# The last modulation tiles and the output form of an adaLN trunk layer on eight cores

### What is the reference?

```python
c_act = silu(c)                                    # (1, 1024)
mod = (c_act @ w_mod + b_mod).reshape(1, 6, 1024)  # six vectors: shift1, scale1, gate1, shift2, scale2, gate2
h = modulate(rmsnorm(x, g_mix), shift1, scale1)
z = h @ w_in                                       # three branches and their gates
...
x = x + gate1 * (merged @ w_o)
h = modulate(rmsnorm(x, g_ffn), shift2, scale2)
a, b = h @ w_13                                    # 2816 columns each
x = x + gate2 * ((silu(a) * b) @ w_2)
return rmsnorm(x, g_final)                         # x * rsqrt(mean(x*x) + 1e-6) * g_final, all float32
```

### Which lines change?

The third of the last four `w_mod` tiles is stored untransposed and multiplied by TensorE with `c` in columns (eight products of one output column); ScalarE adds its bias. The fourth tile arrives in two transfers of 256 KB and is summed in two steps. Biases of the tiles that VectorE sums lie in a column beside the weights, with a 1 beside `c_act`. `x2` is written twice, side by side, so that the token products have 128 rows and the root exists for 64 tokens twice. TensorE turns `x2` by multiplying with a diagonal of the final gains: the output then lies with 2 x 64 tokens on 128 partitions and 512 channels along the row. ScalarE scales and stores one 256-column half, VectorE scales the other and SyncE stores it. The turning of the first 512 channels comes inside the last block of `w_2`, and GpSimd forms the diagonal gains (128 x 1024) ahead of that.

```diff
-        c_act = sb("c_act", [P, D])
+        c_one = sb("c_one", [P, D + 2])
+        c_cols = sb("c_cols", [P, KD])
+        c_act = c_one[:, 0:D]
+        gain = sb("gain", [P, KD, P])
...
-        x2 = sb("x2", [P, KD, OWN])
         whole = sb("whole", [P, WHOLE, TOK])
-        res = merged
+        out_rows = sig[:, 0:2, :, :].rearrange("p a k t -> p (a k t)")
+        x2_twice = sig[:, 2:6, :, :].rearrange("p a (k n) t -> p (a k) n t", n=2)
+        x2 = x2_twice[:, :, 0, :]
...
+        turned = [ps[4], ps[5]]
+        gate_col = ps[3][:, 0:1]
...
-            i = k % KS
-            return raw[:, slab_of[kind, b, k] % RING, i * NB:(i + rows) * NB]
+            n = slab_of[kind, b, k]
+            i = k - slabs[n][2]
+            return raw[:, n % RING, i * NB:(i + rows) * NB]
+
+        last_slots = [slab_of["mod", LAST_MOD, KP * i] % RING for i in range(MOD_TILES)]
+        assert last_slots == list(range(last_slots[0], last_slots[0] + MOD_TILES))
...
-                sp.dma_start(raw[:, n % RING, k % KS * NB:(k % KS + rows) * NB], src).then_inc(s_land[n % RING], 16)
-            for q in range(2):
-                sp.wait_ge(s_out, q + 1)
-                at_q = slice(q * KW, (q + 1) * KW)
-                sp.dma_start(d["out"][:, at_q, :], res[:, at_q, :]).then_inc(s_store, 16)
+                if n < len(slabs) - 1:
+                    sp.dma_start(raw[:, n % RING, 0:rows * NB], src).then_inc(s_land[n % RING], 16)
+            sp.dma_start(raw[:, n % RING, 0:NB], src[:, 0:NB]).then_inc(s_land[n % RING], 16)
+            sp.dma_start(raw[:, n % RING, NB:D], src[:, NB:D]).then_inc(s_last, 16)
+            sp.wait_ge(s_out_dve, 1)
+            sp.dma_start(d["out"][:, HALF:NB], out_rows[:, HALF:NB]).then_inc(s_store, 16)
             sp.wait_ge(s_store, 32)
...
+            nc.gpsimd.memset(c_one[:, D:D + 2], 1.0).then_inc(s_fill, 1)
...
+            nc.gpsimd.tensor_tensor(gain[:, :, :], ident_root[:, :].unsqueeze(1).broadcast_to([P, KD, P]),
+                                    cols(vec[:, V_GFIN:V_GFIN + KD], P), ALU.mult).then_inc(s_gain, 1)
             nc.gpsimd.memset(whole[:, :, OWN:TOK], 0.0).then_inc(s_wfill, 1)
             pool.wait_ge(s_g, B_DOWN - B_UP)
             nc.gpsimd.tensor_copy(whole[:, :, 0:OWN], hidden[:, (B_DOWN - 1 - B_UP) % 2, :, :]).then_inc(s_wrow, 1)
-            root(2, OWN)
+            root(2, TOK)
...
+            act.wait_ge(s_early, 16)
+            nc.scalar.activation(c_cols[:, :], vec[:, V_C:V_C + KD], ACT.Silu).then_inc(s_c_cols, 1)
...
+            f = MOD_TILES * LAST_MOD + 2
+            act.wait_ge(s_pe_gate, 1)
+            nc.scalar.activation(mod_sum[:, f:f + 1], gate_col, ACT.Identity, bias=vec[:, V_BMOD + f:V_BMOD + f + 1])\
+                .then_inc(s_act_gate, 1)
+            act.wait_ge(s_turned, 2)
+            act.wait_ge(s_root, 3)
+            nc.scalar.activation(out_rows[:, 0:HALF], turned[0][:, 0:HALF], ACT.Copy, scale=rstd[:, 0:1])\
+                .then_inc(s_out_act, 1)
+            act.wait_ge(s_out_act, 1)
+            act.dma_start(d["out"][:, 0:HALF], out_rows[:, 0:HALF]).then_inc(s_store, 16)
...
-                    w = weight("mod", j, 2 * i, 2)
+                    w, c_in = weight("mod", j, 2 * i, 2), c_act
+                    if j == LAST_MOD:
+
+                        w, c_in = raw[:, last_slots[i], 0:D + 1], c_one[:, 0:D + 1]
 
                     nc.vector.scalar_tensor_tensor(out=w, in0=w, scalar=1.0,
-                                                   in1=c_act[:, :], op0=ALU.mult, op1=ALU.mult,
+                                                   in1=c_in[:, :], op0=ALU.mult, op1=ALU.mult,
                                                    accum_out=mod_sum[:, f:f + 1]).then_inc(s_mod, 1)
...
-                nc.vector.scalar_tensor_tensor(out=diag[0:n, 0:n], in0=gram[0:n, 0:n], scalar=D * EPS,
-                                               in1=ident[0:n, 0:n], op0=ALU.add, op1=ALU.mult,
-                                               accum_out=sq_sum[0:n, :]).then_inc(s_sq, 1)
+                at_diagonal = stack if i == 2 else ident
+                m = TOK if i == 2 else n
+                nc.vector.scalar_tensor_tensor(out=diag[0:m, 0:n], in0=gram[0:m, 0:n], scalar=D * EPS,
+                                               in1=at_diagonal[0:m, 0:n], op0=ALU.add, op1=ALU.mult,
+                                               accum_out=sq_sum[0:m, :]).then_inc(s_sq, 1)
...
+            def biases_beside_weights():
+
+                at_last = slice(last_slots[0], last_slots[0] + MOD_TILES)
+                nc.vector.tensor_copy(raw[:, at_last, D:D + 1], vec[:, V_BMOD + MOD_TILES * LAST_MOD:V_BMOD + 6 * KD]
+                                      .unsqueeze(2)).then_inc(s_biased, 1)
+
+            def gated_last(*ks):
+
+                for k in ks:
+                    nc.vector.scalar_tensor_tensor(out=x2_twice[:, k, :, :],
+                                                   in0=twice(tiles(comb[(B_END - 1) % 2][:, 0:256])[:, k - KW, :]),
+                                                   scalar=mod_sum[:, 5 * KD + k:5 * KD + k + 1], in1=twice(x1[:, k, :]),
+                                                   op0=ALU.mult, op1=ALU.add).then_inc(s_x2, 1)
+
+            def last_tile_by_halves():
+
+                f, slot = 6 * KD - 1, last_slots[MOD_TILES - 1]
+                dve.wait_ge(*landed("mod", LAST_MOD, KD - KP))
+                w = raw[:, slot, 0:NB]
+                nc.vector.scalar_tensor_tensor(out=w, in0=w, scalar=1.0, in1=c_one[:, 0:NB], op0=ALU.mult, op1=ALU.mult,
+                                               accum_out=raw[:, slot, D + 1:D + 2]).then_inc(s_mod, 1)
+                dve.wait_ge(s_mod, f)
+                dve.wait_ge(s_last, 16)
+                w = raw[:, slot, NB:D + 2]
+                nc.vector.scalar_tensor_tensor(out=w, in0=w, scalar=1.0, in1=c_one[:, NB:D + 2], op0=ALU.mult, op1=ALU.mult,
+                                               accum_out=mod_sum[:, f:f + 1]).then_inc(s_mod, 1)
+                dve.wait_ge(s_mod, f + 1)
+
             def residual(b, gate, src, dst, done):
 
                 q = (b - B_WO) % 2 if b < B_UP else b - B_DOWN
                 dve.wait_ge(s_comb, b + 1)
                 for i in range(KW):
                     k = q * KW + i
-                    ins = nc.vector.scalar_tensor_tensor(out=dst[:, k, :], in0=tiles(comb[b % 2][:, 0:256])[:, i, :],
-                                                         scalar=modc[:, gate, k:k + 1], in1=src[:, k, :],
+                    f = tiles(comb[b % 2][:, 0:256])[:, i, :]
+                    at_k, f, x = (dst[:, k, :], f, src[:, k, :]) if b < B_UP else \
+                                 (dst[:, k, :, :], twice(f), twice(src[:, k, :]))
+                    ins = nc.vector.scalar_tensor_tensor(out=at_k, in0=f, scalar=modc[:, gate, k:k + 1], in1=x,
                                                          op0=ALU.mult, op1=ALU.add)
                     ins.then_inc(done, 1)
...
-            def out_weighted(k0, k1):
-
-                link(nc.vector.tensor_tensor(res[:, k0:k1, :], x2[:, k0:k1, :],
-                                             cols(vec[:, V_GFIN + k0:V_GFIN + k1]), ALU.mult))
...
+            todo[B_END - 1, 1] = [(biases_beside_weights,)]
...
-            mod_tiles(LAST_MOD)
-            mod_columns(5, KW, KD)
-            take(B_END - 1)
-            out_weighted(KW, KD)
+            dve.wait_ge(s_fill, 3)
+            dve.wait_ge(s_biased, 1)
+            mod_tiles(LAST_MOD, 0, 2)
+            dve.wait_ge(s_mod, MOD_TILES * LAST_MOD + 2)
+            dve.wait_ge(s_comb, B_END)
+            gated_last(KW, KW + 1)
+            last_tile_by_halves()
+            gated_last(KD - 1)
+            dve.wait_ge(s_act_gate, 1)
+            gated_last(KD - 2)
             square_sums(2, OWN)
-            out_weighted(0, KW)
-            for q in range(2):
-                at_q = slice(q * KW, (q + 1) * KW)
-                nc.vector.tensor_tensor(res[:, at_q, :], res[:, at_q, :], rooted(2, OWN, KW), ALU.mult).then_inc(s_out, 1)
+            dve.wait_ge(s_turned, 2)
+            dve.wait_ge(s_root, 3)
+            nc.vector.tensor_scalar(out_rows[:, HALF:NB], turned[1][:, 0:HALF], rstd[:, 0:1], None, ALU.mult)\
+                .then_inc(s_out_dve, 1)
...
+            def token_product_last(k, done, n):
+
+                pe.wait_ge(done, n)
+                ins = nc.tensor.matmul(gram[:, 0:OWN], x2_twice[:, k, :, :].rearrange("p n t -> p (n t)"), x2[:, k, :],
+                                       start=k == 0, stop=k == KD - 2)
+                if k == KD - 2:
+                    ins.then_inc(s_gram, 1)
+
+            def turn(q):
+
+                pe.wait_ge(s_gain, 1)
+                for i in range(KW):
+                    k = q * KW + i
+                    ins = nc.tensor.matmul(turned[i // 2][q * OWN:(q + 1) * OWN, i % 2 * P:(i % 2 + 1) * P],
```

(65 more changed lines are left out.)

### What does the profiler show before the change?

One profiled execution on the slowest core, in us unless ns is written; L12 is line 12 of the kernel. 1 busy time (PEld: TensorE's weight loads), 2 busy tenths in 40 slices (PEclk: granted clock), 3 DMA queues, 4 the chain that ended last, 5 costly groups with the idle time before them and its releaser, 6 DMA issues.

```text
span 299.4 us, 2694 instructions; the slowest of 8 cores (297.9 to 299.4 us)
## 1 busy us (share of the span) xinstructions
PE 214.7 (72%) x870; PEld 146.1 (49%) x870; DVE 225.5 (75%) x316; ACT 148.8 (50%) x194; POOL 18.1 (6%) x29
## 2 busy tenths in 40 slices
PE   5220098596998755479886529559999999889874
PEld 1220045244454344367665428447877777545543
DVE  0667617639069497988877697988999999798875
ACT  3000326051150418368885433743999998776720
POOL 2010000000003001020004000210000000010000
PEclk9985559599599995869999957956999999999999
DMA  7999999999999999999999999999999999999971
GB/s 191 306 322 352 340 332 344 341 340 341 351 347 326 322 337 329 351 342 345 347 336 347 349 345 324 321 336 339 348 346 336 344 338 329 339 334 316 327 263 35
DMA packets 14848, 97.00 MB, mean 324 GB/s; under 512 B 1649, under 2 KB 1905, under 8 KB 4210
## 3 DMA queue, kind: packets, MB, share of 16 engines
q1 hardware_dynamic: 14832, 96.82, 96.1%
q10 hardware_dynamic: 2, 0.01, 0.0%
HBM read 96.56 MB, written 0.26 MB: 323 GB/s over the span
## 4 chain that ended last, share of the span: by engine, by line
DMA 48%; DVE 26%; PE 17%; ACT 3%; issue 2%; SPq 1%; POOL 1%; ACTq 0%; DVEq 0%
DMA raw<-in_w_in 18%; DVE w_lo L513 15%; DMA raw<-in_w_mod 11%; DMA raw<-in_w_p 10%; DMA raw<-in_w 9%; PE bank L774 8%; PE bank L738 7%; DVE raw L476 5%; PE bank L799 2%; ACT w_hi L390 1%; POOL rstd L346 1%; SPq L310 1%; ACT h L380 1%; DVE g_hl L610 1%; DVE part L588 1%
## 5 line engine op out<-in xcount | busy, mean ns | idle before, releaser
L513 DVE TENSOR_TENSOR w_lo<-raw,w_hi 128x1024 fp32r<-128x1024 f32 x117 | 140.9, 1237 | 42.3 <-ACT w_hi L390 41.9
L390 ACT ACTIVATE w_hi<-raw 128x1024 fp32r<-128x1024 f32 x117 | 120.3, 1053 | 79.3 <-DMA raw<-in_w_in 58.2
L774 PE MATMUL bank<-w_hi,h_hl 128*128 128x512 f32 x168 | 77.0, 458 | 26.1 <-DVE w_lo L513 22.8
L774 PE MATMUL bank<-w_lo,h_hl 128*128 128x512 f32 x168 | 71.6, 426 | 0.0
L476 DVE SCALAR_TENSOR_TENSOR raw<-raw,c_act 128x1024 f32<-128x1024 f32 x48 | 57.4, 1236 | 12.3 <-DMA raw<-in_w_mod 11.9
L774 PEld LDWEIGHTS bank<-w_hi,h_hl 128*128 128x128 f32 x168 | 35.0, 209 | 43.3 <-issue 25.4
L738 PE MATMUL bank<-raw,h 128*128 128x512 f32 x64 | 36.8, 739 | 25.8 <-ACT h L380 18.2
L774 PEld LDWEIGHTS bank<-w_lo,h_hl 128*128 128x128 f32 x168 | 35.2, 209 | 6.6 <-issue 0.5
L738 PEld LDWEIGHTS bank<-raw,h 128*128 128x128 f32 x64 | 14.8, 240 | 45.5 <-issue 39.6
L799 PEld LDWEIGHTS bank<-stack,halves 128*128 128x128 f32 x232 | 29.9, 192 | 6.8 <-ACT halves L406 4.9
L799 PE MATMUL bank<-stack,halves 128*128 128x64 f32 x232 | 29.7, 271 | 1.9 <-ACT halves L406 1.7
(11 more groups left out here) (109 smaller groups left out, 122.1 us busy)
## 6 DMA issues: line engine op xcount, KB each, us to landing
raw<-in_w SPq DMA_DIRECT2D x27, 1024.0 KB, 21.3
raw<-in_w_in SPq DMA_DIRECT2D x24, 1024.0 KB, 30.3
raw<-in_w_mod SPq DMA_DIRECT2D x22, 1024.0 KB, 28.0
raw<-in_w_p SPq DMA_DIRECT2D x6, 1024.0 KB, 30.1
raw<-in_w SPq DMA_DIRECT2D x12, 512.0 KB, 9.5
raw<-in_w_o SPq DMA_DIRECT2D x4, 1024.0 KB, 30.2
raw<-in_w_mod SPq DMA_DIRECT2D x4, 512.0 KB, 10.0
early<-in_early SPq DMA_DIRECT2D x1, 721.0 KB, 11.5
```

The costliest lines, as they stand in the source:

```text
L390: nc.scalar.activation(w_hi[:, (p - 1) % SPLIT_RING, 0:rows * NB], weight("split", b, k, rows), ACT.Copy)\
L513: nc.vector.tensor_tensor(w_lo[:, at_i, 0:rows * NB], weight("split", b, k, rows), w_hi[:, at_i, 0:rows * NB].bitcast(fp32), ALU.subtract) ...
L774: ins = nc.tensor.matmul(total[b % 2][:, :], stationary(b, k0 + k), w[:, at_i, k * NB:(k + 1) * NB], start=i == 0 and k == 0 and w is w_hi ...
```

### What were the times without the change?

| | before |
|---|---|
| time, median of 2 runs | 301.16 us (300.64 to 301.68) |
| profiled execution: its time, span of the slowest core | 300.64 us, 299.4 us (core 4) |
| spans of the eight cores | 297.9 to 299.4 us |
| busy: PE, DVE, ACT, POOL | 72%, 75%, 50%, 6% of the span |
| share of the 16 DMA engines | 96.1%, mean 324 GB/s |
| mean granted TensorE clock, by core | 0.866 to 0.926 |

### What was predicted before the run?

Loads limit the slowest core until 289.7 us, then a serial tail; the saved sum mostly becomes a wait for TensorE, so the second half is ready near 297.0 instead of 297.4 us: 300.6 us, range 299.6 to 301.5.

### Faster or slower?

Slower: a run takes 0.57% more time than it did.

| | before | changed |
|---|---|---|
| time, median | 301.17 us (300.36 to 302.17) | 302.97 us (301.37 to 305.88) |
| ratio to the kernel before, 95% interval | | 1.0057 [1.0035, 1.008] |
| profiled execution: time, span of the slowest core | 300.64, 299.4 us (core 4) | 304.32, 303.1 us (core 0) |
| spans of the eight cores | 297.9 to 299.4 us | 297.5 to 303.1 us |
| busy: PE, DVE, ACT, POOL | 72%, 75%, 50%, 6% | 73%, 74%, 49%, 7% |

The account below looks back on a forecast made before the run.

Parts of the forecast that it names:

- The sum: Slowest core's tail: combine ends 291.99 us, square sums start near 295.6, second half ready near 297.0 instead of 297.4 us.
- TensorE's row: Behind the last combine: third tile's eight products 2.2 us, two fillers at 2.12 / 8 each, four token products 0.90 us.
- the strongest way to slower: Low clock for eight and four turning products on one core, combine delayed: adds 1 to 2 us, 302.2 us; no own chance.
- a residual step: VectorE behind the last combine: two residual steps 0.43 us, then one step more 0.22 us after the half sums.
- landed before it was wanted: Last block of modulation weights: splitting it does not matter, since it lands before it is wanted; no size given.
- The rival, work ahead of the combine: The experiments' theory B: first turning and doubled products ahead of last pieces delay the last combine at any clock; no chance given.

Follow-up runs that it names:

- both profiles of the changed kernel: The changed kernel's first profiled execution and one from its unaltered repeat on another chip; the repeat took 304.3 us beside 301.22 us, ratio 1.0098 [1.0052, 1.0143].

### Why was the prediction wrong?

The main cause of the measured outcome is TensorE's clock. The last combine adds the two halves of the result of the last block of `w_2`. Behind it the change puts, in one row and on the path that ends the kernel, eight fp32 products of one output column (the third of the last four `w_mod` tiles), two fillers (products whose result nobody reads), four token products and four turning products (`x2` times the diagonal gains). During them the granted clock fell from 1.00 to 0.50 on six of eight cores, and the row took 7.12 us on the slowest core instead of 4.24 us on a core at full clock. With the one column replaced by 128 equal columns and nothing else changed, the clock stayed at 1.00 on all eight cores and the time went from a ratio of 1.0057 [1.0035, 1.008] to one of 0.9977 [0.9958, 0.9996] to the kernel before: from 0.6% slower to 0.2% faster.

- **The sum held at full clock, in part because its errors offset each other.** The prediction added up TensorE's row behind a combine that ends at 291.99 us and had 297.0 us for the end of the last scaling: 6.1 us from the start of the combine. Cores at full clock take 5.85 us, against 6.51 us on the slowest core before, 0.66 us less. With 128 columns in the third tile's products the time is 0.23% lower than before, 0.7 us, about what was forecast for the change as it stood (0.6 us).
- **The step that failed is the clock of that sum.** Every duration of TensorE was taken from rows at 2.4 GHz, the combine's 0.275 us per product and the token products' 0.90 us among them, and its row behind the combine was priced as if it ran at that clock: 2.2 us for the third tile's products, 0.53 for the fillers and 0.90 for the token products. On the slowest core they took 2.55, 1.06 and 1.60 us, and the turning 1.91 us. The prediction did name the low clock as the strongest way to slower, together with a delayed combine, but for the third tile and the turning alone, on one core, at 1 to 2 us and 302.2 us. It came on six cores, and for the fillers and the token products as well, and made the row 2.88 us longer on the slowest one. The measured 302.97 us lies 1.5 us above the range. Being busy did not keep the clock up here: TensorE was listed as busy for 2.00 of 2.00 us in stretches at 0.50.
- **The fillers were not seen as part of the change.** Eight filler products of 512 columns, which the kernel before ran beside VectorE's sums, became two, and the prediction put nothing on the six that went. On the slowest core of the kernel before, TensorE was busy for only 1.93 and 0.90 us of the stretches from 292 and 294 us, and the clock was 1.00 in both. With the third tile back on VectorE, the eight fillers back and the new output form kept, all steps of TensorE ran at their full-clock lengths and the ratio was 0.999 [0.9962, 1.0018].
- **Sizes inside the sum.** The third tile's products took 1.74 us at full clock, not 2.2; a residual step on 128 columns 0.35 us, not 0.22. The fourth tile, split in two transfers, landed before it was wanted, as said: in both profiles of the changed kernel VectorE waited for no transfer ahead of either half sum on any core. The turning of the second half was left out of the sum: at full clock its 1.03 us ends just behind the root, at 1.2 GHz its 1.91 us is last.
- **The rival, work ahead of the combine, is not the main cause.** The turning of the first 512 channels (1.02 us) stands ahead of the combine. Moving it into TensorE's 0.74 us wait for ScalarE's copy gave a ratio of 0.9999 where the single columns stayed, but 0.9979 against 0.9977 where the clock held anyway, so it gained nothing that can be measured there. Four fillers put into that wait, with the turning left ahead, gave 1.0018 [0.9993, 1.0044]. In both runs TensorE worked through the wait and the clock fell later: the third tile's products ran at full clock on eight and on seven cores, against five in the first profile of the changed kernel. Why that delays the fall is not shown. Of the slowest cores in the two profiles of the changed kernel, one had the turning on its way to the combine (no gap in TensorE's work for 9.8 us) and one did not (0.79 us without work ahead of the last products of `w_2`).
- **What stays open.** In each of the profiles of the changed kernel the slowest core also started its last combine 1.3 to 2.0 us later than any core did in the one profile of before. In the first profile that is 1.26 us of the 3.7 us by which the span grew; from combine to last scaling it took 8.74 us instead of 6.51, 2.23 us more. These are single executions, and the later combine there followed a later landing of the last piece of `w_2`, at 286.11 us. In the run with 128 columns the gain of 0.7 us is about the tail's shortening of 0.66 us, so nothing of a later combine is seen there; it was not isolated. The six missing fillers and the single columns were not taken apart either: with 128 columns the clock held beside the two fillers that were left, and no run has all eight fillers behind single columns. The changed kernel was not run on the chip of the run with 128 columns; what compares on one chip is the pair with the turning moved in both, 301.25 us with single columns and 299.87 us with 128. Why the clock fell in the row of single columns, at another point on each core, is open.

The Trainium skill, "TensorE: Matmul & The Clock Gate", in its Part 1 on the clock gate, says that "the default state is throttled, and activity releases the throttle", and that the clock has two levels, 1.2 and 2.4 GHz. The granted 0.50 and 1.00 of these traces and the ratio of 1.91 to 1.03 us for the same four turning products agree with that.

### What carries over to other kernels?

When work moves to TensorE, price it at both clocks and look at what it does to the clock: a row of single-column products is listed as busy, and yet the clock fell in it or behind it on six of eight cores, which turned a gain of 0.2% into a loss of 0.6%. Where the loading of the 128 x 128 operands sets the pace of fp32 products (listed as 1.87 us for these eight, with one column and with 128), widening the moving side costs almost nothing (1.84 instead of 1.74 us for eight) and is cheaper than extra products (0.57 us for two fillers). And when the spans of cores that execute the same program spread apart, compare the same group of instructions on a short and on a long core first: a factor near two in TensorE's groups (1.91 against 1.03 us for the four turning products) points at the clock.

### What did the runs show of the hardware?

- Eight fp32 products of 128 x 128 by one column took 1.73 to 1.74 us at full clock and by 128 columns 1.84 us.
- The granted clock fell although TensorE had no idle time in the stretch: on core 0 of the changed kernel its instructions follow each other from 292.15 us to 300.38 us, and the clock is 0.50 from 294 us on. The last wait ahead of that row was 0.74 us, which the kernel before had in the same place and kept 1.00.
- The fall came at another point on each core: before the end of the third tile's products on three cores of the first profile, behind them on three, not at all on two. The time is that of the slowest core, so the kernel is slower as soon as one core has both a late combine and an early fall, as cores 0 and 3 had in that profile.
